# Expert down weights issued from a second engine's DMA queue in a mixture-of-experts trunk

### Which function is being tuned?

```python
def swiglu(x, wg, wu, wd):
    return (jax.nn.silu(x @ wg) * (x @ wu)) @ wd

# wg, wu: (64, 1024, 256); wd: (64, 256, 1024); 8 of 64 experts for each token
ys = lax.map(expert_block, (xs, block_exp))      # swiglu of each expert on its tokens
out = jnp.zeros((T + 1, D), x.dtype).at[slot_tok].add(ys * slot_w[:, None])
return out[:T] + swiglu(x, sg, su, sd)
```

### What was edited?

SyncE no longer issues the downs of pairs 3 to 31 of either layer. ScalarE issues them on its own DMA queue, right behind the eviction of the pair that has used their place, into the same places and with the same semaphores. The downs of the first three pairs and of the spill expert, the overflow path and all other loads stay with SyncE.

```diff
--- before.py
+++ after.py
@@ -547,29 +547,23 @@
                 sp.wait_ge(sh_up, 2 * l + 2)
                 load_weights(l, 5, extra[1], "gu", ld_gu_x[l][1])
 
-                def load_pair(i, half, gu_before, dn_before, load):
+                def load_pair(i, half, gu_before, load):
                     sp.wait_ge(pe_gu[l], gu_before)
                     for b in range(2):
                         load(l, 2 * i + b, 2 * half + b, "gu")
-                    sp.wait_ge(pe_dn[l], dn_before)
-                    for b in range(2):
-                        load(l, 2 * i + b, 2 * half + b, "dn")
 
                 sp.wait_ge(pe_gu[l], 1)
                 for b in range(2):
                     load_expert(l, 6 + b, b, "gu")
                 sp.wait_ge(sh_done, l + 1)
                 load_weights(l, 5, extra[1], "dn", ld_dn_x[l][1])
-                sp.wait_ge(pe_dn[l], 2)
-                for b in range(2):
-                    load_expert(l, 6 + b, b, "dn")
                 for half in range(1, 3):
-                    load_pair(half + 3, half, half + 1, 2 * half + 2, load_expert if half == 1 else load_expert_at)
+                    load_pair(half + 3, half, half + 1, load_expert if half == 1 else load_expert_at)
                 with sp.Fori(1, N_DEEP) as it:
                     for third in range(3):
-                        load_pair(3 * it + third + 3, third, 3 * it + third + 1, 6 * it + 2 * third + 2, load_expert_at)
-                load_pair(PAIRS - 2, 1, PAIRS - 3, 2 * PAIRS - 6, load_expert)
-                load_pair(PAIRS - 1, 2, PAIRS - 2, 2 * PAIRS - 4, load_expert_at)
+                        load_pair(3 * it + third + 3, third, 3 * it + third + 1, load_expert_at)
+                load_pair(PAIRS - 2, 1, PAIRS - 3, load_expert)
+                load_pair(PAIRS - 1, 2, PAIRS - 2, load_expert_at)
 
                 sp.wait_ge(rt_table, l + 1)
                 nov = sp.value_load(table[0:1, 0:1], min_val=0, max_val=MAXOVF)
@@ -1519,6 +1513,20 @@
                     for k in steps:
                         gathered(KC * (t + 1) + k, PLACES[(c // 3 + 1) % 2], k, PY if k == steps[-1] else PG)
                     y_parts(i)
+                    if c < PAIRS - 5:
+                        load_down(2 * i + 6, c % 3, 2 * i + 2)
+                    elif c in (PAIRS - 4, PAIRS - 3):
+                        load_down(2 * i + 4, c % 3, 2 * i + 2)
+
+                def load_down(e, half, before):
+
+                    act.wait_ge(pe_dn[l], before)
+                    for b in range(2):
+                        s = 2 * half + b
+                        w, loaded = (ring[:, s, :], ld_dn[l][s]) if s < 4 else (extra[b], ld_dn_x[l][b])
+                        src = exp_w_down[l, e + b:e + b + 1] if type(e) is int else exp_w_down[l, bass.ds(e + b, 1)]
+                        act.dma_start(w[:, 4096:6144], src.rearrange("e (p j) n -> (e p) (j n)", j=FC)
+                                      ).then_inc(loaded, 16)
 
                 act.wait_ge(y_moved, 32 * l + 16)
                 for k in range(KC):
```

### What does the profiler show before the change?

One profiled execution on the slowest core, in us unless ns is written; L12 is line 12 of the kernel. 1 busy time (PEld: TensorE's weight loads), 2 busy tenths in 40 slices (PEclk: granted clock), 3 DMA queues, 4 the chain that ended last, 5 costly groups with the idle time before them and its releaser, 6 DMA issues.

```text
span 1285.9 us, 18888 instructions
## 1 busy us (share of the span) xinstructions
PE 1257.0 (98%) x6956; PEld 699.1 (54%) x6956; DVE 442.9 (34%) x1503; ACT 327.5 (25%) x728; POOL 62.3 (5%) x94
## 2 busy tenths in 40 slices
PE   7999999999999999999999899999999999999998
PEld 5776775544554455445454478554454445444544
DVE  3696372222222222222234727322222222222222
ACT  2486321221122112111131523222112212221211
POOL 0395000000000000000000000000000000000000
PEclk9999999999999999999999999999999999999999
DMA  9988999999999999999998786799999999999994
GB/s 331 382 335 365 406 395 397 417 419 419 421 421 419 420 421 421 421 420 420 392 382 346 173 359 229 304 407 419 419 420 421 421 420 421 421 420 420 420 418 194
DMA packets 87303, 497.43 MB, mean 387 GB/s; under 512 B 10889, under 2 KB 19761, under 8 KB 31952
## 3 DMA queue, kind: packets, MB, share of 16 engines
q1 hardware_dynamic: 86672, 496.47, 95.5%
q10 hardware_dynamic: 576, 0.22, 0.1%
HBM read 493.26 MB, written 3.41 MB: 386 GB/s over the span
## 4 chain that ended last, share of the span: by engine, by line
PE 86%; DVE 6%; DMA 4%; ACT 2%; issue 1%; POOL 0%; ACTq 0%; SPq 0%; DVEq 0%
PE ps L1024 33%; PE ps L1056 17%; PE ps L1067 9%; PE ps L995 7%; PE ps L661 4%; DMA S<-in_exp_w_up_dram 3%; DVE ps L1729 3%; PE ps L789 3%; PE ps L938 2%; PE ps L629 2%; PE ps L1042 1%; PE ps L979 1%; DMA W<-in_norm_ffn_dram 1%; PE ps L1034 1%; PE ps L649 1%
## 5 line engine op out<-in xcount | busy, mean ns | idle before, releaser
L1024 PE MATMUL ps<-ring,xg 128*64 128x512 f32 x1344 | 296.4, 593 | 0.2
L1024 PEld LDWEIGHTS ps<-ring,xg 128*64 128x64 f32 x1344 | 101.6, 137 | 189.4 <-issue 175.0
L1024 PE MATMUL ps<-S,xg 128*64 128x512 f32 x704 | 154.9, 592 | 1.2 <-DMA S<-in_exp_w_up_dram 1.2
L1056 PE MATMUL ps<-ring,W 128*64 128x512 f32 x672 | 153.5, 598 | 0.0
L2025 DVE TENSOR_TENSOR ypart<-ps,ypart 128x512 fp32r<-128x512 f32 x128 | 88.6, 692 | 179.8 <-ACT ypart L1514 179.8
L2014 DVE SCALAR_TENSOR_TENSOR vec<-silu_h,W,ps 128x256 f32<-128x256 f32 x64 | 30.8, 482 | 333.7 <-ACT silu_h L1508 333.6
L1067 PEld LDWEIGHTS ps<-comb,ypart 128*128 128x128 f32 x1024 | 126.3, 190 | 18.6 <-issue 18.6
L1067 PE MATMUL ps<-comb,ypart 128*128 128x256 f32 x1024 | 135.2, 285 | 0.0
L1508 ACT ACTIVATE silu_h<-ps 128x256 f32<-128x256 f32 x64 | 24.7, 386 | 408.2 <-PE ps L1024 408.2
L1503 ACT ACTIVATE xg<-ps 128x384 f32<-128x384 f32 x176 | 83.3, 492 | 168.0 <-PE ps L995 168.0
L1514 ACT ACTIVATE ypart<-ps 128x512 fp32r<-128x512 f32 x128 | 76.5, 597 | 184.6 <-PE ps L1056 184.6
(11 more groups left out here) (265 smaller groups left out, 1141.2 us busy)
## 6 DMA issues: line engine op xcount, KB each, us to landing
ring<-in_exp_w_gate_dram SPq DMA_DIRECT2D x86, 1024.0 KB, 16.1
ring<-in_exp_w_up_dram SPq DMA_DIRECT2D x86, 1024.0 KB, 19.4
ring<-in_exp_w_down_dram SPq DMA_DIRECT2D x86, 1024.0 KB, 19.2
S<-in_exp_w_gate_dram SPq DMA_DIRECT2D x44, 1024.0 KB, 16.8
S<-in_exp_w_up_dram SPq DMA_DIRECT2D x44, 1024.0 KB, 20.2
S<-in_exp_w_down_dram SPq DMA_DIRECT2D x44, 1024.0 KB, 19.3
ring<-in_ada_w_dram SPq DMA_DIRECT2D x24, 1024.0 KB, 20.5
S<-in_ada_w_dram SPq DMA_DIRECT2D x16, 1024.0 KB, 15.1
```

The costliest lines, as they stand in the source:

```text
L1024: mm = pe.matmul(PGU[64 * b:64 * b + 64, :].rearrange("p (h f) -> p h f", h=2), xg[:, places[k][m], 64 * b:64 * b + 64], gate_up_of(w[b])[ ...
L1056: mm = pe.matmul(bank[64 * b:64 * b + 64, :], hidT[:, j, 64 * b:64 * b + 64], down_of(w[b])[:, j, n * 512:(n + 1) * 512], start=(j == 0), ...
```

### How fast was the old version?

| | |
|---|---|
| time, median of 3 runs | 1286.98 us (1286.47 to 1287.19) |
| span of the profiled execution | 1285.9 us |
| TensorE busy | 1257.0 us, 98% |
| VectorE busy | 442.9 us, 34% |
| ScalarE busy | 327.5 us, 25% |
| bytes moved by DMA | 497.43 MB, mean 387 GB/s |
| SyncE's DMA queue | 496.47 MB, 95.5% of 16 engines' span |
| chain that ended last | PE 86%, DVE 6%, DMA 4%, ACT 2%, issue 1% |

### Faster or slower?

The kernel now needs 1.1% more time.

| | before | after |
|---|---|---|
| time, median | 1286.72 us (1286.23 to 1287.19, 4 runs) | 1301.95 us (1300.68 to 1304.0, 4 runs) |
| span of the profiled execution | 1285.9 us | 1298.8 us |
| TensorE waits for expert gates and ups | 1.2 us | 11.4 us |
| bytes moved by DMA | 497.43 MB | 497.43 MB |

The change made the kernel slower: ratio 1.0114, 95% interval 1.0102 to 1.0126, or 15.2 us at the medians. The profiled execution is the fastest of the four, 12.9 us over its counterpart.

A forecast was written before the change was run, and what follows sets the result against it. It took TensorE and the DMA engines (420 GB/s) as both full, so only order moves: plus 5.0 us in each layer, 10.0 us from 1287.0 to 1297.0, a little less sharing giving 1296 us, range 1287.5 to 1303.

The forecast's parts named there:

- nothing to win: Pair loop: TensorE has no gaps, 14.32 us a pair, and over 455 us waits 0.5 us for a load.
- two queues share evenly: End of the loop: pair 31's downs share evenly with about 13 us of older loads, costing the ups 5.0 us.
- downs pass older loads: With two queues, downs needed 10 us later pass gates and ups that are already waiting.
- The rival that the queues are served in order of issue: Both queues served by issue time, so nothing changes: 1287 us; chance of same 0.20.
- the issues fit on ScalarE: ScalarE's two issues, 0.81 us on SyncE, fit in its idle 6.27 us before the next silu.
- where the cost falls: End of each layer's loop: pair 31's downs delay ups by 5.0 us; pair 30 loses similarly within the same total.
- the reading of the backlog: Pair loop: backlog grows, up loads going from 14.1 to 26.7 us to land, and is used up exactly at the end.
- the bound by the bytes: End of the loop: pairs 30 and 31 together lose no more than the bytes allow, plus 5.0 us in a layer.
- the sum: Both layers' loop ends together: plus 10.0 us, from 1287.0 to 1297.0 us.
- The forecast cost: Downs of the last two pairs passing gates and ups at the loop's end: plus 5.0 us in a layer.
- Fuller DMA engines through two queues: Over a 450 us loop, 1.5% more throughput takes away backlog and load waits: 1285 us; chance of faster 0.08.

### Why was the prediction right in direction and range, and wrong in where the time goes?

**Main cause.** The kernel works through 32 pairs of experts a layer. A pair's weights (gates, ups and downs, 1 MB each for each expert) go into one of three places, which is free again when the product of the pair three before it (two before it for pairs 30 and 31) is done. The downs, on a queue of their own, are served alongside the gates and ups that were issued earlier. They land 11.3 us after issue instead of 27.1, far ahead of their use, and the ups pay: the last up of a pair came to need 36.03 us, all that its place in the buffers allows. From there TensorE is paced by the loads, 14.96 us a pair instead of 14.24, for 9 pairs of layer 0 and 12 of layer 1. In the profiled executions that made layer 0's loop 5.6 us longer and layer 1's 7.5 us, which is the 12.9 us of the whole span to within 0.2 us; TensorE's waits for gates and ups rose from 1.2 to 11.4 us. That it is the order and not the second queue is shown by a kernel that splits every pair's loads between the same two queues by expert, each queue in the old order: it took 1287.81 us beside 1287.74 for the kernel before, ratio 1.0002 with an interval of 0.9991 to 1.0013.

**Right: nothing to win.** The prediction said that TensorE is without gaps and hardly waits for loads, so the change could remove nothing. Its load waits in the expert loops were 1.2 us in the whole execution before. (The prediction took 14.32 us for a pair; that is one pair, and the mean of three is 14.24.)

**Right: two queues share evenly, and downs pass older loads.** It forecast an even share. In the 10 us in which two downs moved, their queue moved 2.10 MB and the other 2.11 MB. The Trainium skill, in "DMA: Bandwidth & Descriptors", section "Queues, rings and completion order", says that each DMA engine goes round between the queues that have work, a packet at a time. The trace agrees: 282 packets against 289, and the downs no longer wait behind the other queue's backlog. They landed 11.6 us after issue where an up took 16.5 us, and 11.3 us where an up took 32.2. The rival that the queues are served in order of issue, with no change in time, falls with it.

**Right: the issues fit on ScalarE.** It sits idle 6.9 to 7.3 us before each silu, and TensorE releases it.

**Wrong: where the cost falls.** The prediction put all of it on the last pairs, where the downs of pair 31 pass its gates and ups. In the changed kernel pairs 30 and 31 don't wait at all: pair 31's ups land some 7 us ahead of their use. With the downs of those two pairs put back behind their gates and ups the kernel still took 1301.92 us. The step that failed is the reading of the backlog, as something that a kernel uses up only at the end of the loop. The prediction read it off the time from issue to landing, 26.7 us for an up late in the loop, which looks like 9 us of room against the 36 us at which TensorE stalls. But that time starts at the issue, and SyncE's issues themselves were held up, one gate's by 6.16 us. The last up of pair 29 in layer 1 was issued at 1197.67 us, 8.1 us behind the end of the product that frees its place. The two ups of that pair had a median of 27.1 us, which puts it at about 1224.8, and its product starts at 1225.03. So the kernel before came to pair 29 with almost no slack, and the slack shrinks by 0.7 us a pair. An estimate from these numbers: downs that pass with 2 MB, 5.0 us at 420 GB/s, move the point without slack some 7 pairs forward, to pair 22; measured were 20 and 17.

**Wrong: the bound by the bytes.** "Plus 5.0 us in a layer" takes it that the DMA engines stay busy to the end, so that all bytes have landed by the old time plus what was reordered. But a stalled TensorE frees places late. In layer 1 SyncE issued nothing for 27 us ahead of pair 30, which uses the place of pair 28, and with no backlog left the engines fell from 408 to 208 GB/s for 5 us. The change lost 15.2 us, where the sum had 10.0 and the forecast 9. That the total came near the forecast is partly luck: the prediction's wait at the end did not occur, and stalls that it had not foreseen took its place.

**The forecast cost exists, but it doesn't add.** With only the downs of pairs 30 and 31 moved to ScalarE, and nothing else, the kernel took 1299.73 us: two waits of together 8.2 us, one for pair 30 of each layer, and up to 1.7 us more for the 32 matmuls behind each, in layer 1 at a granted clock of 0.83. It was sized at 5.0 us a layer, and the loops are 4.7 and 5.7 us longer. A third cost was not in the sum: 16 matmuls behind layer 0's loop took 5.41 instead of 3.72 us, with a granted clock of 0.69. A kernel that already stalls in the middle meets the end without a backlog and doesn't pay the waits.

**Rival not borne out.** Fuller DMA engines through two queues, 1.5% more throughput, would have given 1285 us. The rate in the loop is 420 GB/s with one queue and with two. The Trainium skill, in "DMA: Bandwidth & Descriptors", section "Issuing engines are not separate DMA queues", says that loads started from several engines run on the same 16 DMA engines and save only the time to initiate them. The trace agrees, 420 GB/s in both.

**Open.** Why the stalls start at pair 17 in one loop and at 20 or 21 in another was not tried; each pair more costs 0.7 us. Nor was it tried what makes the clock fall behind layer 0's loop when only the last two pairs' downs are moved.

### To carry to other kernels

When one queue always has loads waiting and the consumer is nearly as fast, the order of issue is a schedule: here, moving the loads that are needed last to a second queue gave them half of the bandwidth at the expense of those that are needed first. Split such a stream so that each queue keeps the order of need, as one expert each did at no cost. And read the slack of a load from the moment its place is free, not from its issue: where issues last microseconds instead of 0.4, a part of the delay is in front of them.

### What did the runs show that was not expected?

- With many loads waiting in its queue the issuing engine was held up: 2.09 us and up to 6.16 us for one issue of 1 MB on SyncE late in the loop, against 0.33 to 0.38 us early in it. Two queues with half of the loads each showed 0.33 to 0.40 us in the same stretch. Moving the downs away took most of this cost from SyncE (the longest issue there was then 1.39 us), and the kernel got slower all the same.
- The downs' queue moved nothing for 3.4 us after its two downs were issued at 1149.58 us, and then half of the bytes (2.10 of 4.21 MB in 10 us) until they had landed.
- A wait of 4.58 us for a load was followed by a window with a granted clock of 0.83, and 32 matmuls took 8.64 instead of 7.04 us. The 20 waits of up to 0.9 us in the changed kernel left the clock at 1.00. But with the downs a pair later there were 23 waits of at most 1.0 us, and 16 matmuls behind layer 0's loop took 5.21 instead of 3.72 us, with a granted clock of 0.72 from 665 to 670 us. So the length of a single wait does not settle it.
